# An encoder block on one core: a Fourier stage on a quarter of the frequencies, the group merge moved, and expert turns regrouped

**Profile.** How to read it: one execution, slowest core, us unless ns; L and a number is a source line. 1 busy time by engine, 2 the same in 40 slices (tenths; PEclk the granted TensorE clock), 3 DMA queues, 4 the chain that set the end, 5 groups by cost and what they waited for, 6 DMA issues and landing times. The chain is left out here.

```text
span 3374.0 us, 44752 instructions
## 1 busy us (share of the span) xinstructions
PE 3188.0 (94%) x17164; PEld 2743.7 (81%) x17164; DVE 1848.3 (55%) x2739; ACT 1450.2 (43%) x1997; POOL 120.3 (4%) x133
## 2 busy tenths in 40 slices
PE   5999999999999999939999999999999999999993
PEld 4878788964878775529999999999999999999993
DVE  4141313053343422577767776776677667767773
ACT  4141313123332312226555655565556555655553
POOL 0000000000000000000000000000000000000000
PEclk9999596999999999959999999999999999999997
DMA  4001000031323352226776777677767776777664
GB/s 166 25 33 36 22 25 33 14 107 41 99 87 100 112 171 109 77 91 225 230 236 234 245 230 236 228 245 237 236 230 244 241 230 226 247 238 226 234 225 165
DMA packets 456891, 542.96 MB, mean 161 GB/s; under 512 B 13131, under 2 KB 372811, under 8 KB 456684
## 3 DMA queue, kind: packets, MB, share of 16 engines
q1 hardware_dynamic: 449644, 516.71, 45.4%
q0 software_dynamic: 7168, 25.17, 3.4%
HBM read 502.37 MB, written 39.47 MB: 161 GB/s over the span
## 5 line engine op out<-in xcount | busy, mean ns | idle before, releaser
L1461 PE MATMUL ps<-xsplit,wh 128*128 128x384 f32 x4096 | 1168.8, 360 | 2.2 <-DVE xsplit L1556 2.2
L1463 PE MATMUL ps<-xsplit,wl 128*128 128x192 f32 x4096 | 1026.6, 251 | 0.0
L1549 DVE TENSOR_TENSOR wl<-raw,wh 128x2048 fp32r<-128x2048 f32 x384 | 876.7, 2284 | 116.3 <-ACT wh L1506 115.2
L1506 ACT ACTIVATE wh<-raw 128x2048 fp32r<-128x2048 f32 x384 | 734.1, 1912 | 349.1 <-PE ps L1485 323.2
L1463 PEld LDWEIGHTS ps<-xsplit,wl 128*128 128x128 f32 x4096 | 783.9, 191 | 0.6
L1461 PEld LDWEIGHTS ps<-xsplit,wh 128*128 128x128 f32 x4096 | 770.3, 188 | 3.0 <-issue 2.4
L1520 ACT ACTIVATE low<-ps 128x384 f32<-128x384 f32 x256 | 126.0, 492 | 435.3 <-PE ps L1463 435.3
L1565 DVE TENSOR_TENSOR gu<-ps,low 128x384 f32<-128x384 f32 x256 | 142.8, 558 | 221.0 <-ACT low L1520 221.0
L1078 DVE TENSOR_TENSOR glow<-graw,ghigh 128x1024 fp32r<-128x1024 f32 x72 | 88.1, 1225 | 236.1 <-ACT ghigh L1034 236.1
L1480 PE MATMUL ps<-wh,hsplit 128*128 128x512 f32 x512 | 202.5, 395 | 0.0
L1482 PE MATMUL ps<-wl,hsplit 128*128 128x512 f32 x512 | 200.6, 392 | 0.0
(11 more groups left out here) (209 smaller groups left out, 4368.8 us busy)
## 6 DMA issues: line engine op xcount, KB each, us to landing
raw<-in_w_exp_gate_dram SPq DMA_DIRECT2D x128, 1024.0 KB, 5.5
raw<-in_w_exp_up_dram SPq DMA_DIRECT2D x128, 1024.0 KB, 7.8
raw<-in_w_exp_down_dram SPq DMA_DIRECT2D x128, 1024.0 KB, 6.1
graw<-in_w_gate_dram SPq DMA_DIRECT2D x96, 256.0 KB, 2.8
wraw<-in_w_in_dram SPq DMA_DIRECT2D x12, 1024.0 KB, 5.0
graw<-in_w_four_br_dram SPq DMA_DIRECT2D x24, 384.0 KB, 3.7
xin<-in_x_dram SPq DMA_DIRECT2D x12, 512.0 KB, 3.9
xres<-in_x_dram SPq DMA_DIRECT2D x12, 512.0 KB, 3.6
```

Source lines behind the costliest of these rows:

```text
L1461: pe.matmul(ps[:, bank, 0:2 * CAP], wh[:, q % AHEAD, tile], xsplit[:, k, :, :].rearrange("p s t -> p (s t)"), start=k == 0, stop=False)
L1463: mm = pe.matmul(ps[:, bank, CAP:2 * CAP], wl[:, q % AHEAD, tile], xsplit[:, k, 0, :], start=False, stop=k == KT - 1)
L1506: act.activation(cut_part(wh, q), raw_part(q), ACT.Copy).then_inc(w_high, 1)
L1549: dve.tensor_tensor(cut_part(wl, q), raw_part(q), cut_part(wh, q).bitcast(F32), ALU.subtract).then_inc(w_cut, 1)
```

**Timings so far.**

| | us |
|---|---|
| median of 3 runs | 3375.51 |
| lowest and highest | 3372.78 and 3378.36 |
| the profiled execution's time | 3376.17 |
| its span | 3374.0 |
| TensorE busy | 3188.0 (94%) |
| VectorE busy | 1848.3 (55%) |
| ScalarE busy | 1450.2 (43%) |
| Fourier block, first to last matmul | about 688.7 to 829.7 |

**Computes.**

```python
# attention: three groups, merged by their softmax denominators
wts = jax.nn.softmax(jnp.stack(lses, axis=0), axis=0)
att = jnp.sum(wts[..., None] * jnp.stack(outs, axis=0), axis=0)
...
def fourier_mix(u):      # u: (B, S, 6*128)
    uf = u.astype(jnp.float32).reshape(B, S, F_GROUPS, F_CH)
    y = jnp.fft.fftn(uf, axes=(1, 3), norm="ortho").real
    return y.reshape(B, S, F_W).astype(u.dtype)
...
mix = gates[:, :, 0] * (att @ w_attn_br[l]) + gates[:, :, 1] * (four @ w_four_br[l])
x = x + mix @ w_out[l]
...
# experts: C tokens each (128 of the prompt, 64 of the sample)
gate, idx = lax.top_k(aff.T, C)
xe = xt[idx]
h = silu(xe @ w_eg) * (xe @ w_eu)
ye = (h @ w_ed) * gate
```

**Change tried.** The position table holds a quarter of the frequencies, cosine and sine side by side, with the column of the sine at zero frequency replaced by the values at the quarter frequency. For one item TensorE multiplies u with it for even and for odd positions. Sums and differences of both go through the channel matmuls, cosine and sine apart, and sums and differences of those results give the four quarters of the output; the last quarters are written backwards. Two matmuls of two columns per item give the frequencies at zero and at the quarter. The group merge, its loads and its exponentials move into the block of the attention and the u projection. In it, the last weight block is loaded, rounded and split later than before. In the experts, the eight prompt turns come before the eight sample turns.

```diff
-    angle = 2 * np.pi * ((t[:, None] * np.arange(n // 2)[None, :]) % n) / n
-    both = np.stack([np.cos(angle), np.sin(angle)], 1) / np.sqrt(n * P)
+    angle = 2 * np.pi * ((t[:, None] * np.arange(n // 4 + 1)[None, :]) % n) / n
+    cos, sin = np.cos(angle), np.sin(angle)
+    sin[:, 0] = np.where(t % 2 == 0, cos[:, -1], sin[:, -1])
+    both = np.stack([cos[:, :-1], sin[:, :-1]], 1) / np.sqrt(n * P)
...
 # sync, block of attention and u projection
-                sp.wait_ge(p_mm, BLOCK_END[9])
-                load_in_block(sp, 11)
...
+                sp.wait_ge(s_max, 4 * NU)
+                for t in range(NT):
+                    if t == 6:
+                        sp.wait_ge(p_mm, BLOCK_END[9])
+                        load_in_block(sp, 11)
+                    if t >= 2:
+                        sp.wait_ge(a_at, 3 * (t - 1))
+                    load_comb(sp, t)
...
 # scalar, u projection
                 for p in range(3 * NT):
-                    if p == NT:
+                    if p == 3 * NT // 2:
                         high_block(act, 11)
                     act.wait_ge(p_mm, PB[NG] + p + 1)
                     act.activation(u[:, p % NT, p // NT * WB:(p // NT + 1) * WB], ps[:, 6 + p % 2, 0:WB], ACT.Copy).then_inc(u_ev, 1)
+                    if p % 2 == 0 and 2 <= p < 2 * NT + 2:
+                        merge_exps(p // 2 - 1)
...
 # vector, u projection
-                low_block(dve, 11)
+                for t in range(NT):
+                    if t == 9:
+                        low_block(dve, 11)
+                    weights(t)
+                    merge(t)
...
 # tensor, Fourier block
+                def positions(i):
                     c, s = items[i]
+                    q = quarter(i)
+                    nt = 2 * q // P
+                    if i >= 2:
+                        pe.wait_ge(f_pm, 2 * (i - 1))
+                    for par in range(2):
+                        first = (0 if s == 0 else 8) + par * nt
+                        for j in range(nt):
+                            mm = pe.matmul(ps[:, 2 * (i % 2) + par, 0:2 * q], u[:, first + j, c * P:(c + 1) * P],
+                                           tabs[s][:, par * nt + j, :, :].rearrange("p c k -> p (c k)"),
+                                           start=j == 0, stop=j == nt - 1)
+                    mm.then_inc(f_e, 1)
+
+                def over_channels(i):
+                    q = quarter(i)
+                    pe.wait_ge(f_pm, 2 * (i + 1))
+                    if i:
+                        pe.wait_ge(f_fo, i)
                     for part in range(2):
+                        pe.matmul(ps[:, 4 + part, 0:2 * q], chan_sb[:, part, :], pm[:, i % 2, part, 0:2 * q], start=True, stop=True)
+                    pe.matmul(ps[:, 7, 0:2], chan_sb[:, 0, :], ez[:, i % 2, 0:2], start=True, stop=False)
+                    pe.matmul(ps[:, 7, 0:2], chan_sb[:, 1, :], ez[:, i % 2, 2:4], start=False, stop=True).then_inc(f_f, 1)
...
                 for i in range(len(items)):
                     if i in (0, F_GROUPS):
                         pe.wait_ge(*((f_tabP, 16) if i else (f_tabS, 32)))
+                    positions(i)
                     if i:
+                        over_channels(i - 1)
+                    merged(i)
+                over_channels(len(items) - 1)
...
 # scalar, Fourier block: per item the odd sums, then the cosine results of the item before
+                    act.activation(ob[:, i % 2, 0:2 * q], ps[:, odd, 0:2 * q], ACT.Copy)
+                    act.activation(ez[:, i % 2, 0:2], ps[:, even, q:q + 1].broadcast_to([P, 2]), ACT.Copy)
+                    act.activation(ez[:, i % 2, 2:3], ps[:, odd, q:q + 1], ACT.Copy)
+                    act.activation(ez[:, i % 2, 3:4], ps[:, odd, q:q + 1], ACT.Copy, scale=-1.0).then_inc(f_ob, 1)
...
+                    act.activation(fixed[:, 0, 0:4:2], of_kind(ps[:, 4, 0:2 * q], q, 0, 1).rearrange("p h k -> p (h k)"), ACT.Copy)
+                    act.activation(fixed[:, 0, 1:4:2], ps[:, 7, 0:2], ACT.Copy)
+                    act.activation(fe[:, i % 2, 0:2 * q], ps[:, 4, 0:2 * q], ACT.Copy).then_inc(f_fe, 1)
...
 # vector, Fourier block
+                    for sign, op in enumerate((ALU.add, ALU.subtract)):
+                        dve.tensor_tensor(pm[:, b, :, sign * q:(sign + 1) * q], even, odd, op).then_inc(f_pm, 1)
...
+                    dve.tensor_tensor(up, cos, sin, ALU.add)
+                    row = fourT[:, c, base + size - 1:base + size]
+                    down = bass.AP(tensor=row.tensor, offset=row.offset, ap=[row.ap[0], [-size // 2, 2], [-1, q - 1]])
+                    dve.tensor_tensor(down, cos, sin, ALU.subtract).then_inc(f_fo, 1)
...
+                for k in range(2):
+                    sums(k)
                 for i in range(len(items)):
...
+                    even_odd(i)
+                    if i < F_GROUPS:
+                        sums(i + 2)
                     if i:
+                        outputs(i - 1)
+                outputs(len(items) - 1)
...
 # tensor, experts
-                    for k in range(KT):
-                        at_col = (k % 2) * CAP
-                        pe.transpose(ps[:, k // 2, at_col:at_col + CAPS[0]], xg[0][:, k * P:(k + 1) * P], ident[:, :])
-                        mm = pe.transpose(ps[:, k // 2, at_col + CAPS[0]:at_col + CAP], xg[1][:, k * P:(k + 1) * P],
-                                          ident[0:CAPS[1], 0:CAPS[1]])
-                        if k % 4 == 3:
-                            mm.then_inc(x_T, 1)
+                    for s, first in ((0, 0), (1, CAPS[0])):
+                        for k in range(KT):
+                            at_col = (k % 2) * CAP + first
+                            mm = pe.transpose(ps[:, k // 2, at_col:at_col + CAPS[s]], xg[s][:, k * P:(k + 1) * P],
+                                              ident[0:CAPS[s], 0:CAPS[s]])
+                            if s == 1 and k % 4 == 3:
+                                mm.then_inc(x_T, 1)
```

More of the change, by code:

```diff
@@ L204, in encoder @@
         u = at("u", 128, [P, NT, F_W])
[L205 to L211, removed]
+        tabP = at("tabP", 112, [P, 8, 2, 256])
+        tabS = at("tabS", 164, [P, 4, 2, 128])
+        comb = at("comb", 168, [P, 2, NG, AROW])
+        cw = at("cw", 174.25, [P, 64])
+        attk = at("attk", 180, [P, NT, GW])
+        pm = at("pm", 168, [P, 2, 2, 512])
+        ob = at("ob", 176, [P, 2, 2 * 256])
         chan_sb = at("chan_sb", 192.5, [P, 2, P])
+        fe = at("fe", 193.5, [P, 2, 512])
+        ez = at("ez", 197.5, [P, 2, 4])
         alow = at("alow", 48, [P, GW // P, TOKENS], F32R)
@@ L466, in _, with load_comb @@
                     body(i)
+        a_ld = sems("a_ld", 2)
+        a_max, a_w, a_exp, a_at, a_T, a_ev = (sem(n) for n in ("a_max", "a_w", "a_exp", "a_at", "a_T", "a_ev"))
+        def load_comb(sp, t):
+            sp.dma_start(comb[:, t % 2, :, :], attrows[:, t * P:(t + 1) * P, :].rearrange("g p f -> p g f")).then_inc(a_ld[t % 2], 16)
         p_mm, q_ev, kv_ev, u_ev = sem("p_mm"), sem("q_ev"), sem("kv_ev"), sem("u_ev")
@@ L708, in _, with merge_exps @@
                             high_block(act, 3 * g + 4)
+                def merge_exps(t):
+                    act.wait_ge(a_max, 2 * (t + 1))
+                    act.activation(cw[:, 16:28], cw[:, 4:16], ACT.Exp).then_inc(a_exp, 1)
                 for p in range(3 * NT):
-                    if p == NT:
+                    if p == 3 * NT // 2:
                         high_block(act, 11)
@@ L745, in outputs @@
                     dve.tensor_copy(orow[:, n % 3, 0:GW], ps[:, 6 + n % 2, 0:GW]).then_inc(o_ev, 1)
[L747 to L771, removed]
@@ L772, in _ @@
-                low_block(dve, 11)
[L775 to L865, removed]
-                def exps(t):
-                    act.wait_ge(a_max, 2 * (t + 1))
-                    act.activation(cw[:, 16:28], cw[:, 4:16], ACT.Exp).then_inc(a_exp, 1)
-                def merged(t):
-                    act.wait_ge(a_T, t + 1)
-                    if t == 0:
-                        act.wait_ge(f_x, KT)
-                    act.activation(attT[:, :, t * P:(t + 1) * P], ps[:, 6, 0:2 * P].rearrange("p (h t) -> p h t", h=2),
-                                   ACT.Copy).then_inc(a_ev, 1)
-                for i in range(len(items)):
-                    sums(i, 0)
-                    sums(i, 1)
-                    even_half(i)
-                    exps(i)
-                    if i:
-                        merged(i - 1)
-                merged(NT - 1)
-            @block.vector
-            def _(dve):
@@ L927, in merge @@
                     dve.wait_ge(a_at, 3 * t + 2)
-                    if t >= 2:
-                        dve.wait_ge(a_T, t - 1)
-                    dve.tensor_tensor(attk[:, t % 2, :], b[:, 0, 0:GW], b[:, 2, 0:GW], ALU.add).then_inc(a_at, 1)
-                def butterfly(i):
-                    c, s = items[i]
-                    base, size = SEQS[s]
```

(145 more changed lines are left out.)

**After the run.** The edit saved 2.8% of the run time.

The changed kernel took 3281.43 us (median of 4 runs, 3277.0 to 3286.06), the kernel before 3376.94 us beside it. The ratio is 0.9715, with a 95% interval of 0.9691 to 0.9739: faster by 95.5 us. The four executions of the changed kernel fall into two pairs, 3277.0 and 3277.9 us, and 3285.0 and 3286.1 us; the profiled one is 3285.0.

What follows compares the result with a forecast made beforehand. TensorE was taken to set the pace in the stages touched. Fourier 55, earlier start 2, merge -2 and turns 20 sum to 75 us saved, from 3375.5 to about 3300 us, range 3284 to 3322.

Steps and rivals of the forecast that it cites:

- The Fourier block, -55 forecast: Fourier stage: halved position and channel matmuls take the prompt part from 105 to about 58 us, sample part 33 to 28.
- The 5 us that it added: Fourier sample part: added to about 23 us of matmuls for ScalarE copies, four VectorE passes and an xn sum per item.
- The merge under the u projection, +2 forecast: u projection: the group merge moves under it, and its loads may delay a few evictions, charged 2 us.
- The earlier start, -2 forecast: Start of the Fourier stage: half-sized tables let it begin some 2 us earlier.
- The turns, -20 forecast: Experts: grouping sixteen turns by shape takes them from 3.7 to 2.3 us per expert, about 20 us over 16 experts.
- The strongest way to slower: u projection: ScalarE waits for the merge before each eviction, TensorE falls to half clock, about 105 us more, 3406 us.

**Why the prediction was right in direction and too small.**

**Main cause.** The kernel became 95.5 us faster (3376.94 to 3281.43 us) for two reasons, both on TensorE. The Fourier block streams half as many columns: its position matmuls for the prompt fell from 84.4 to 42.2 us, and the block from 145.6 to 88.0 us. And the expert turns (the sixteen transposes of gathered tokens per expert, eight of 128 rows for the prompt and eight of 64 for the sample) no longer change shape at every instruction: they fell from 3.62 to 1.60 us, which with what follows from it gave 37.6 us. With the turns alone put back to the alternating order the kernel took 3319.1 us, so about 38 us belong to them and about 58 us to everything else.

**The Fourier block, -55 forecast, -57.6 measured: right.** The prediction read from a TensorE busy for 96 to 100% of the block that matmuls set the pace, and halved them; TensorE's busy time in the block fell from 139.1 to 78.4 us. (Its own terms, 105.8 to 58 and 33.3 to 28, give 53 rather than 55.) The 5 us that it added for a chain of copies and sums in the sample part were generous: TensorE waited for that chain 1.7 us there and 3.7 us in both parts together. That the stage was not held by the merge beside the matmuls is shown too: the kernel before, with the merge left out, had a block of 143.5 us, 2.1 less.

**The merge under the u projection, +2 forecast, about -1.7 measured: wrong side, small.** The charge was for copies out of PSUM that the merge would delay. VectorE's work there went from 8 to 44 us and TensorE's matmuls ran without a gap through all of it. Between the first and the last matmul of the projection the time fell from 107.4 to 105.7 us. The windows place the gain (columns: window and length, busy us of PE, PEld, DVE, ACT and POOL with counts, granted clock, DMA share and GB/s). Before, one stretch of 12 us held 10.50 us of TensorE work:

```profile
610.40:622.40 12.00, 10.50 (x87) 10.29 (x87) 2.29 (x1) 3.23 (x5) 0.00 (x0) 1.00 0.27 87
```

After, the same stage has no such gap in the stretch in which the same weight block comes in:

```profile
630.40:642.40 12.00, 12.00 (x103) 12.00 (x102) 6.84 (x28) 3.60 (x8) 0.00 (x0) 1.00 0.27 69
```

ScalarE used to round the last weight block before it copied out tile 12, and stood 4.60 us waiting for that block's load; it now does so before tile 18, when the data is there. The rounding before and then after (start us, duration us, in brackets the idle time before it and what ended it):

```profile
616.26 1.91 ACT L295 ACTIVATE whigh<-wraw 128x2048 fp32r<-128x2048 f32 x1 [4.60 <-DMA wraw<-in_w_in_dram]
636.86 1.91 ACT L300 ACTIVATE whigh<-wraw 128x2048 fp32r<-128x2048 f32 x1
```

TensorE's only wait for a copy of the u projection, 1.5 us, is gone with it. The later rounding was not tried by itself.

**The earlier start, -2 forecast, -1.5 measured: right.** The wait for the tables and the channel matrix fell from 6.6 to 5.1 us. The sample's table went from 1024 to 512 KB, as the prediction argued; the merge's loads left the same stretch, and the two were not tried apart.

**The turns, -20 forecast, -37.6 measured: the step that failed.** The prediction saw that alternating turns cost 0.46 us a pair and uniform ones little, and that all of it lay on TensorE's path. (The profile's page does not give the 99% that it reads for the expert stage; the stage's window has TensorE busy for all of its 1809.1 us.) The mechanism was right and the term was too small, for three reasons.
- It priced all sixteen turns after the change by 128-column turns of the routing at 0.13 us. They took 1.60 us and not 2.3: 0.12 us for a prompt turn and 0.08 us for a sample turn. Per expert the gain was 2.02 us, not 1.4, and 15 experts made 30.3 us of it. The first expert's turns, at a granted clock of 0.50, gained 2.2 us.
- It rounded twice to the small side: sixteen turns at 0.13 us are 2.1 us and were put at 2.3, and 16 experts at 1.4 us are 22.4 us and were put at 20.
- It put what follows the turns at nothing. In the alternating order three of fifteen stretches of turns were followed by matmuls at half clock (0.43 us between starts instead of 0.23), about 1.6 us each. With grouped turns there was none. That is another 4.8 us, and the spells came back in the same places when the alternating order was put back.

The price is that of a step between turns of different shape. With 16, 8 and 2 such steps per expert (alternating, in runs of two, grouped) the turns took 3.62, 2.47 and 1.60 us, that is 0.144 us a step, and the middle value had been computed beforehand. With alternating order but equal shapes, the sample turns widened to 128 rows and columns, they took 1.66 us. Rows and columns were made equal together, so which of the two carries the price is open. The Trainium skill's page "TensorEngine Tiling (Array Packing)", section Key Properties, says that "Changing tiling mode (not just tile) drains the TensorE". The page does not say whether a plain turn of 64 rows between turns of 128 counts as another mode, and no run here shows a drain as such; what the runs show is the 0.144 us for one step.

**The strongest way to slower did not happen.** ScalarE waiting for the merge ahead of each copy would have starved TensorE; TensorE was busy without a gap from 582.4 to 678.4 us, and the granted clock of the whole u projection was 0.98. The 0.91 from which the prediction let it fall was that of a window that began 14.4 us earlier, in the attention; the u projection alone had 0.96 before.

**What disturbs the sum.** In the profiled pair the unchanged attention took 8.5 us more after than before, with the same instructions, 18.1 and 18.4 us of idle time and a mean granted clock of 0.87 and 0.86, so the traces show 91.2 us where the medians show 95.5. The attention of the changed kernel and of its variants, the same code in all of them, ended at 572.7 to 582.4 us in different executions, so that a single pair of runs cannot settle a term under 10 us; the distances within the experts can, as they repeat to 0.04 us outside the spells of half clock.

**What to carry to other kernels.**

When TensorE has no idle time, look at small instructions between large ones by the distance between their starts: a 128-row and a 64-row turn in alternation cost 0.46 us a pair, in runs of one shape 0.12 + 0.08. Group instructions by shape before anything else is rearranged, or give them one shape: here even turns that streamed data that nobody reads took 1.66 us, against 1.60 grouped and 3.62 alternating. Price each term with a row of the very shape it will have, and look at what follows a slow stretch as well as at the stretch itself.

**What the runs showed of the hardware that was not expected.**

A change of operand shape between two neighbouring turns, 128 and 64 rows, costs 0.144 us at a granted clock of 1.00, with the same sequence of PSUM banks or another, and it adds up linearly over 2, 8 and 16 steps.

Spells of half clock (1.2 instead of 2.4 GHz) appeared behind some of the alternating turns although TensorE showed no idle time ahead of them: behind three of fifteen, the first, fifth and twelfth, in the kernel before and again in the run with the alternating order put back. In the kernel before without the merge, whose turns alternate too, only the fifth and the twelfth were followed by one. None appeared in the three kernels whose turns took 1.60, 1.66 and 2.47 us. Where the alternating order had been put back, TensorE was granted, in the fifth expert, 1.00 during the 3.63 us of alternating turns and 0.50 for 3.4 us of matmuls behind them. Why only these few of the fifteen met it is open.

Turns with twice the columns were not twice as dear: in one shape throughout, sixteen turns of 128 columns took 1.66 us, 0.10 us each, and the eight turns of 64 columns in a row 0.08 us each, with the step behind them counted in.
